# The state-output products of a streaming encoder block, made for two PSUM tiles at a time

## What was changed

Two tiles are made together. TensorE waits for the banks of both, makes the 16 products of 128 rows of the two tiles, and then the 32 products of 64 rows. `YGROUP` pairs the tiles so that the first of a pair takes its states from partitions 0 to 63 and the second from partitions 64 to 127; of four products in a row, two come from the one half and two from the other. Since the products of a bank quadrant are now open together, only the first column of a tile clears (`start=g % 4 == 0`). Both tiles are told full at once (`m_full` by 2). In `back` the pairs stand in the steps S0 and S2, and `sum_ple` in S1; S3 has no tile. `number_back` numbers the four tiles in a row (which gives them the same numbers). What ACT and DVE do, and in which step, is not changed; DVE writes tile qq to the place `YGROUP[qq]` of `Y2`.

```diff
+YGROUP = (0, 2, 1, 3)
@@ number_back
-        number(("Y", w, 0), ("Y", w, 1))
+        number(*[("Y", w, j) for j in range(4)])
         if v is not None:
             number_ple_norm(v)
-        number(("Y", w, 2), ("Y", w, 3))
@@ tensor_program
-            def ssm_out(w, qq):
-                if qq == 0:
+            def ssm_out(w, pair):
+                if pair == 0:
                     pe.wait_ge(scan_done, w + 1)
-                key = ("Y", w, qq)
-                begin(key)
+                keys = [("Y", w, 2 * pair + i) for i in range(2)]
+                for key in keys:
+                    begin(key)
+                parts = []
                 for gg in range(4):
-                    parts = []
-                    for ph in range(2):
-                        g = (2 * qq + ph) * 4 + gg
-                        parts.append((g, g % 16, slice((g // 16) * 64, (g // 16) * 64 + 64), bank(key)[ph * 64:(ph + 1) * 64, gg * 128:(gg + 1) * 128]))
-                    for g, gp, hs, o in parts:
-                        pe.matmul(o, lhsT=U[:, g, :], rhs=RTt[:, g, :], start=True, stop=False)
-                    for g, gp, hs, o in parts:
+                    for key in keys:
+                        for ph in range(2):
+                            g = (2 * YGROUP[key[2]] + ph) * 4 + gg
+                            parts.append((g, g % 16, slice((g // 16) * 64, (g // 16) * 64 + 64), bank(key)[ph * 64:(ph + 1) * 64, gg * 128:(gg + 1) * 128]))
+                for g, gp, hs, o in parts:
+                    pe.matmul(o, lhsT=U[:, g, :], rhs=RTt[:, g, :], start=g % 4 == 0, stop=False)
+                for gg in range(4):
+                    four = parts[4 * gg:4 * gg + 4]
+                    for g, gp, hs, o in four:
                         pe.matmul(o, lhsT=Sabf[hs, gp, :], rhs=Qs[hs, gp, 0, :], start=False, stop=False)
-                    for g, gp, hs, o in parts:
-                        ins = pe.matmul(o, lhsT=Sabf[hs, 16 + gp, :], rhs=Qs[hs, gp, 1, :], start=False, stop=True)
-                ins.then_inc(m_full, 1)
+                    for g, gp, hs, o in four:
+                        ins = pe.matmul(o, lhsT=Sabf[hs, 16 + gp, :], rhs=Qs[hs, gp, 1, :], start=False, stop=gg == 3)
+                ins.then_inc(m_full, 2)
@@ front_back
-                for qq in range(4):
-                    ssm_out(w, qq)
+                for pair in range(2):
+                    ssm_out(w, pair)
+                    yield
                     yield
@@ back
                 ssm_out(w, 0)
                 yield
+                sum_ple(v)
+                yield
+
                 ssm_out(w, 1)
-                sum_ple(v)
-                yield
-
-                ssm_out(w, 2)
-                yield
-                ssm_out(w, 3)
+                yield
                 yield
@@ gelu_out
-                yo = Y2[:, :, qq * 64:(qq + 1) * 64].rearrange("p t (g c) -> p g t c", g=4)
+                yq = YGROUP[qq]
+                yo = Y2[:, :, yq * 64:(yq + 1) * 64].rearrange("p t (g c) -> p g t c", g=4)
```

More of the change, by code:

```diff
@@ L781, in back @@
                 yield
-                ssm_out(w, 1)
                 sum_ple(v)
                 yield
-                ssm_out(w, 2)
+                ssm_out(w, 1)
                 yield
-                ssm_out(w, 3)
                 yield
```

## The program it belongs to

```python
h = h + 0.5 * swiglu(rmsnorm(h, g1), w1, w3, w2)          # D_FF = 2816
z = rmsnorm(h, g_mix) @ w_in
s = scan(abar, bbar @ z[..., :512])                       # per group, complex, over time
y = einsum(c_re, s_r) - einsum(c_im, s_i) + d_skip * z[..., :512]
y = gelu(y); y = y * sigmoid(y @ w_glu + b_glu)
y = concat(rmsnorm(y), rmsnorm(pool(z[..., 512:])))
h = h + y @ w_out
h = h + 0.5 * swiglu(...)
h = h + sigmoid(rmsnorm(h) @ w_gate) * rmsnorm(p @ w_proj)
out = rmsnorm(h)
```

## The kernel as it stood

| | us |
|---|---|
| median of 2 timed runs | 2636.34 (2636.16 to 2636.52) |
| the profiled execution's own time | 2634.79 |
| its span on the slowest core (core 2) | 2633.2 |
| spans of the 8 cores | 2611.6 to 2633.2 |
| TensorE busy on core 2 | 2427.3 (92%) |
| VectorE / ScalarE / GpSimd busy | 1227.8 / 998.0 / 236.1 |
| mean granted clock of TensorE | 0.97 |

### Its profile

How to read it: one execution, slowest core, us unless ns; L and a number is a source line. 1 busy time by engine, 2 the same in 40 slices (tenths; PEclk the granted TensorE clock), 3 DMA queues, 4 the chain that set the end, 5 groups by cost and what they waited for, 6 DMA issues and landing times.

```text
span 2633.2 us, 37258 instructions; the slowest of 8 cores (2611.6 to 2633.2 us)
## 1 busy us (share of the span) xinstructions
PE 2427.3 (92%) x12739; PEld 1112.1 (42%) x12988; DVE 1227.8 (47%) x2283; ACT 998.0 (38%) x1457; POOL 236.1 (9%) x206
## 2 busy tenths in 40 slices
PE   4676987988999999999999999999999999989897
PEld 1243433433444444444444444444444444434343
DVE  3662543553435544374435544374435544273334
ACT  4533332423424254243424254243424254223443
POOL 0000000100300030100300030100301030000130
PEclk8888989999999999999999999999999999999998
DMA  9999996578474536545474536545474536423352
GB/s 276 297 199 269 215 171 172 191 162 206 140 232 168 169 119 205 191 149 172 138 234 169 169 120 204 193 148 172 138 235 168 168 120 203 161 89 136 136 163 97
DMA packets 103029, 465.22 MB, mean 177 GB/s; under 512 B 11584, under 2 KB 11968, under 8 KB 70848
## 3 DMA queue, kind: packets, MB, share of 16 engines
q1 hardware_dynamic: 72144, 379.33, 45.0%
q0 software_dynamic: 8096, 24.77, 7.2%
q10 hardware_dynamic: 22608, 58.73, 6.7%
HBM read 445.62 MB, written 58.72 MB: 192 GB/s over the span
## 4 chain that ended last, share of the span: by engine, by line
PE 81%; DMA 11%; DVE 3%; ACT 3%; issue 2%; ACTq 0%; SPq 0%; DVEq 0%; POOLq 0%
PE psum L436 41%; PE psum L449 20%; PE psum L415 8%; DMA sb_hT<-wpack 7%; PE psum L546 4%; PE psum L562 2%; DMA sb_wslots<-wscratch 2%; PE psum L404 1%; DMA sb_wslots<-wpack 1%; PE psum L465 1%; ACT sb_wslots L1024 1%; PE psum L467 1%; DVE sb_R L1699 1%; DMA wscratch<-sb_wslots 1%; PE psum L592 1%
## 5 line engine op out<-in xcount | busy, mean ns | idle before, releaser
L436 PE MATMUL psum<-sb_hnF,sb_wslots 128*128 128x512 bf16 x5507 | 1279.6, 385 | 36.2 <-DVE sb_hid L1389 17.4
L436 PEld LDWEIGHTS psum<-sb_hnF,sb_wslots 128*128 128x128 bf16 x5632 | 551.1, 99 | 704.1 <-issue 72.9
L449 PE MATMUL psum<-sb_hid,sb_wslots 128*128 128x512 bf16 x2758 | 622.3, 384 | 49.6 <-ACT sb_wslots L1024 18.9
L1389 DVE TENSOR_TENSOR sb_hid<-sb_silu_t,psum 128x512 bf16<-128x512 f32 x352 | 242.0, 687 | 746.0 <-PE psum L436 598.9
L449 PEld LDWEIGHTS psum<-sb_hid,sb_wslots 128*128 128x128 bf16 x2816 | 277.3, 99 | 390.0 <-issue 68.3
L928 ACT ACTIVATE sb_silu_t<-psum 128x512 f32<-128x512 f32 x352 | 210.0, 597 | 353.4 <-PE psum L436 330.0
L897 ACT ACTIVATE sb_sqF<-sb_hT 128x512 bf16<-128x512 f32 x200 | 122.0, 626 | 560.8 <-DVE sb_hT L1441 555.2
L1441 DVE SCALAR_TENSOR_TENSOR sb_hT<-psum,sb_hT 128x512 f32<-128x512 f32 x128 | 88.5, 692 | 436.4 <-PE psum L449 436.4
L2056 POOL TENSOR_TENSOR sb_R<-sb_R,sb_rstdE 128x512 f32<-128x512 f32 x56 | 80.9, 1445 | 1101.8 <-DVE sb_R L1629 1101.8
L415 PE MATMUL psum<-sb_hnM,sb_wslots 128*128 128x512 bf16 x727 | 166.0, 379 | 1.5 <-ACT sb_R L961 0.4
L546 PE MATMUL psum<-sb_yT,sb_wslots 128*128 128x512 bf16 x504 | 115.3, 379 | 1.3 <-DMA sb_wslots<-wscratch 0.8
(11 more groups left out here) (135 smaller groups left out, 1727.1 us busy)
## 6 DMA issues: line engine op xcount, KB each, us to landing
sb_wslots<-wscratch SPq DMA_DIRECT2D x211, 1024.0 KB, 5.8
sb_wslots<-wscratch SPq DMA_DIRECT2D x112, 704.0 KB, 5.3
sb_yT<-x SPq DMA_DIRECT2D x112, 256.0 KB, 6.6
sb_hT<-wpack SPq DMA_DIRECT2D x17, 1024.0 KB, 13.7
sb_hT<-x ACTq DMA_DIRECT2D x64, 256.0 KB, 5.2
out<-sb_hT ACTq DMA_DIRECT2D x64, 256.0 KB, 4.0
wscratch<-wpack POOLq DMA_DIRECT2D x15, 1024.0 KB, 35.9
wscratch<-sb_wslots ACTq DMA_DIRECT2D x13, 1024.0 KB, 12.3
```

The costliest lines, as they stand in the source:

```text
L436: ins = pe.matmul(up_bank(m, second), lhsT=slot_of(blk)[:, o:o + 128], rhs=hnF[:, k, :], start=k == 0, stop=k == 7)
L449: ins = pe.matmul(dn_bank(dt_), lhsT=slot_of(blk)[:, k * 128:(k + 1) * 128], rhs=hid[:, k, :], start=k == 0, stop=k == NM - 1)
L1389: return dve.tensor_tensor(out=o, in0=a, in1=b, op=op)
```

## Timing with the edit

The kernel now needs 1.3% less time.

| | before | changed kernel |
|---|---|---|
| timed runs, us (the main group of each) | 2635.57 to 2640.89 | 2602.97 to 2610.46 |
| ratio (95% interval) | | 0.9867 (0.9827 to 0.9907) |
| profiled execution, own time / span, us | 2634.79 / 2633.2 | 2601.46 / 2599.9 |

The median of all 11 runs of the changed kernel, 2761.43 us, counts executions in which the cores of one die ran at a lower granted clock, such as come with either kernel, so the table and the ratio leave them out. The middle of the main group is 2606.35 us, 3 us under the forecast of 2609.4. The means of the two main groups are 2637.5 and 2606.2 us, 31.3 us apart, a ratio of 0.988. The 0.9867 is what comes out if the kernel before's run of 2664.18 us, the next above its main group, is counted too (2606.2 / 2641.3). So the kernel became faster by 1.2 to 1.3%, with an interval of 0.9 to 1.7%.

The account below looks back on a forecast made before the run. TensorE was taken to bound windows 1 to 6. Twelve pairs there (25.3 us) plus window 7 (1.6) gave 26.9 us off the median 2636.34: 2609.4 us, range 2603 to 2619.

Parts of the forecast that it names:

- A pair's price: Two tiles made together in windows 1 to 6: 1.33 us instead of 3.44, saving 2.11 us a pair.
- The seven steps of the 128-row part: Eight pairs of 128-row products in a pair of tiles: first step 0.08, six at 0.06, sum 0.44 us.
- The change of form: One change from 128-row to 64-row products in a pair of tiles: 0.17 us.
- The 64-row part: 32 products of 64 rows in a pair of tiles, four at once: 0.08 + 6 x 0.066 = 0.48 us.
- its sign of failure: The forecast fails if the step of the 64-row products is not near 0.066 us.
- The exit: From the last products of a pair of tiles to the next block: 0.15 us.
- the first rival: In the 64-row part the input halves take turns: 0.92 us, a pair 1.77, kernel 2615.6 us; chance 0.22.
- A price for each product: Rival: each product costs 0.023 us whatever runs beside it, 64-row part 0.63, kernel 2611.2 us; chance 0.04.
- The slower case: Rival: turning between input halves with the same output half costs 0.17 us a step or more, about 2642 us; chance 0.03.
- Readers and banks: Walk of window 2: tile 0's bank is free 2.2 us before the second pair; late-readers rival about 2621 us, chance 0.06.
- Window 7: DVE 1.6 us earlier at the pooling sums' end, the rest a longer TensorE wait; bounds 0 and 1.6.
- Window 0: Gain taken up by the waits for weight loads behind it: 0, with 1.6 us as the other end.

## Looking back

### Why the prediction was right, and where a term missed

- **What bounds the kernel.** Held: the saving in TensorE's work of the windows 1 to 6 went into the span one to one, 4.43 us a window.
- **A pair's price.** Forecast 1.33 us, measured 1.23; the saving 2.21 instead of 2.11 a pair. Entry 0.09 as forecast. The seven steps of the 128-row part 0.42 instead of 0.44: each further one 0.056, not 0.060. The change of form 0.15 instead of 0.17: the 0.17 was read behind a single pair, and the first step of a run of one form is 0.08, not 0.056, so it held 0.024 that a long run pays once. The 64-row part 0.415 instead of 0.48, and this is the largest miss: I took four products at the rate of the transposes, 0.033 for two, as if they were handed over at 8 ns an instruction. They start every 0.056, the time of their columns, so that rate was not a limit of handing over. The prediction named as its sign of failure a step that is not near 0.066; the 0.056 found lies nearer to the 0.054 that it gave for the columns alone, so the term had the right mechanism (four at once) and the wrong limit. The exit came as forecast, 0.15.
- **Do the two halves run together.** Yes, and worth 0.44 us a pair, by the run with one half per pair, against the 0.44 by which the first rival stood off (0.92 - 0.48). The rule of the Trainium skill (TensorEngine Tiling (Array Packing), Key Properties) that tiles operate independently is borne out by the trace for all four at once.
- **A price for each product.** Refuted: four products in 0.056 us are 14 ns each, where the rival had 23. The Trainium skill (TensorE: Matmul & The Clock Gate, "Wait — 56ns, not 53.3ns?") gives about 25 ns as the least time from one start to the next. The trace disagrees for products that go to different parts of the array: four start within 0.01 us (912.797 to 912.807), and the mean is 14 ns.
- **The slower case.** Refuted by both orders of the halves, at 0.056 a step.
- **Readers and banks.** No wait for `gelu_out`, as walked, and the walk's numbers stood the test of the pair put a step earlier (1.73 us of wait for 1.6).
- **Window 7.** The direction was right, the term too small: 1.6 forecast, 3.3 measured on core 2 and 2.8 in the mean of the eight. Up to the pooling products core 2 gains 2.16: DVE's two waits (0.84 and 0.40) went as forecast, but `hid` in S1 came 0.74 us sooner (7.25 us behind the first product, 7.99 before) instead of 0.37. The pair was 0.42 shorter there, and the clock was back at 1.00 after 5.1 us from its first product (2313.5) instead of 6.2 (2344.6); that second part was luck, as the 6.2 is 5.0 to 6.3 on the eight cores before and the 5.1 is 5.0 to 6.0 after. The 0.2 us still missing go with the two waits: a DVE instruction that needn't wait starts 0.08 us before the recorded end of the one ahead (2317.04 against 2316.25 + 0.87), so each wait that goes gives back 0.08 more than its length. The mean of the eight cores up to the pooling products is 1.8, close to the 1.6. The other 1.15 us of core 2 (1.0 in the mean) come behind that, and there I had looked for a loss only: a longer wait would bring more of the lower clock behind it. The stretches of the lower clock, before and then after:

```profile
2365.10:2371.90 6.80, 5.82 (x15) 0.50 0.01 4
```

```profile
2330.60:2337.40 6.80, 4.24 (x10) 0.50 0.00 1
```

  Both last 6.8 us. Before, it begins 0.4 us after the wait is over (2364.70), so all of it slows work. After, it begins inside the longer wait, 1.9 us before that ends (2332.52), and only 4.9 us of it slow work (4.8 to 5.3 on the eight cores). What that is worth shows in the up block behind the first pooling products. Core 1 of the kernel before stands in the third line, as its stretch of lower clock behind the same wait is only 3.4 us (the other seven have 6.8):

```profile
2366.73 6.18 PE L436 MATMUL psum<-sb_hnF,sb_wslots 128*128 128x512 bf16 x16
...
2334.55 4.82 PE L436 MATMUL psum<-sb_hnF,sb_wslots 128*128 128x512 bf16 x15
...
2360.24 4.30 PE L436 MATMUL psum<-sb_hnF,sb_wslots 128*128 128x512 bf16 x16
...
2358.20:2361.60 3.40, 2.75 (x7) 0.50 0.03 7
```

  From its start to the next pooling product the block takes 6.02 us before (until 2372.75), 4.87 after (until 2339.42) and 4.14 on core 1 (until 2364.38), with 5.2, 2.9 and 1.4 us of it at the lower clock. Each microsecond at the lower clock costs half a microsecond, and the 1.15 us of core 2 are all in this block. The gain comes from where the lower clock falls, and not from less work on TensorE; why it begins where it does is open.
- **Window 0.** Forecast as nothing, since the waits for weight loads follow. What it gained can't be seen behind their scatter, so this term is neither confirmed nor refuted.
- **The sum.** 26.9 forecast; 4.43 x 6 + 3.3 = 29.9 from the steady windows and the tail on core 2, 29.4 with the mean tail of 2.8. The main groups of the runs differ by 31.3 us. So the forecast was short by 1.3 us in the steady windows (12 pairs at 0.10) and by 1.2 in window 7, and the last 2 us lie within the scatter of the load stage.

### What to carry to other kernels

On TensorE, products that contract 128 rows and products that contract 64 shouldn't alternate: here each change cost 0.12 us, two in a column of six small products, more than the products themselves. Group them by form as far as the PSUM banks allow, which alone gave two thirds of the gain, and then let products of the two input halves and the two output halves follow closely, so that four run in the time of one. Before grouping, walk the banks: the group must wait for all of its banks at once, and one step less between the pairs would have given back 1.8 of 4.4 us.

### What the runs showed that was not expected

- Behind a longer wait of TensorE the work went faster: the stretch of lower clock that had followed the wait began inside it (4.9 us of slowed work instead of 6.8 on core 2).
- Sixteen 128-row products ordered by output half took 0.81 us where by turns they took 0.57 and strictly one after the other some 0.99 would be expected: TensorE overlapped the end of one run with the start of the next, over three steps of 0.056.
- The stage of weight loads ahead of window 1 differs by 9 us on the slowest core between two executions of the same code, as much as a third of the whole effect. The period of a steady window repeats within 0.05 us on core 2; on other cores single ones are longer.
